# Storing bf16 weights from their slots and reading them back, in a two-layer streaming-encoder kernel

### Which function is being tuned?

```python
for i in range(DEPTH):                      # DEPTH = 2
    mod = silu(c) @ ada_w[i] + ada_b[i]     # adaLN: shift, scale, gate, twice
    sh_m, sc_m, g_m, sh_f, sc_f, g_f = jnp.split(mod, 6, axis=-1)
    h = modulate(rms_norm(x, norm_gains[i, 0]), sh_m, sc_m)
    h = short_conv_mixer(...) if i == 0 else chunked_rel_attention(...)
    x = x + g_m[:, None, :] * rms_norm(h, norm_gains[i, 1])
    h = modulate(rms_norm(x, norm_gains[i, 2]), sh_f, sc_f)
    h = (silu(h @ w_gate) * (h @ w_up)) @ w_down          # 1024 -> 2816 -> 1024
    x = x + g_f[:, None, :] * rms_norm(h, norm_gains[i, 3])
```

### What was edited?

ffn0's 17 FFN units join the list STREAM, so that they have places in the HBM tensor wbf. SyncE stores each from its slot as bf16 (`keep_w`) during ffn0 tiles 1 to 3, at every third gate/up pair, six in a tile and five in the last. For ffn0 tile 4 SyncE's `load_w` reads them back into the ring, where GpSimd cast them again. Attention's first k item, the first bias loads and every reuse of such a slot wait for the stores. The background casts of layer 1 at adaLN items become 20 instead of 14; the other five are issued during attention tile 1.

```diff
@@ constants @@
-STREAM = SECOND
+STREAM = SECOND + AGAIN
...
-    if name in STREAM_AT or name in AGAIN and tile == RESIDENT:
+    if name in SECOND or name in AGAIN and tile == RESIDENT:
         return name, tile
@@ TensorE: unit(), kq() @@
-            if name not in STREAM_AT:
+            if key[1] is None:
                 w.wait_ge(self.w_cast[s], key)
             else:
                 w.wait_ge(self.w_load[s], key)
...
+            if item == ("k", 0, 0):
+                for name in AGAIN:
+                    w.wait_ge(self.w_bf[STREAM_AT[name]], name)
@@ freed() @@
         w.wait_ge(self.mm, item)
+        if before[1] is None and before[0] in AGAIN:
+            w.wait_ge(self.w_bf[STREAM_AT[before[0]]], before[0])
@@ GpSimd @@
-            if key[0] not in STREAM_AT:
+            if key[1] is None:
                 before = LOADS.before[key]
...
-            if i < 14:
+            if i < 20:
                 at = late[i + 4]
-            elif i < 23:
-                at = ("S", 1, 24 + 4 * (i - 14))
             else:
-                at = ("S", 2, 8 * (i - 23))
+                at = ("S", 1, 16 + 8 * (i - 20))
@@ SyncE @@
+        def keep_w(name):
+            key = (name, None)
+            s = LOADS.slot[key]
+            nk, width = shape_of(name)
+            i = STREAM_AT[name]
+            w.wait_ge(self.w_cast[s], key)
+            e.dma_start(out=self.wbf[i, :, 0:nk * width], in_=self.slots[s][:, 0:nk * width]).then_inc(self.w_bf[i].sem, self.w_bf[i].add(name))
...
                 w.wait_ge(self.mm, ("u", ("ffn0", RESIDENT - 1), JC - 1))
+                for name in AGAIN:
+                    w.wait_ge(self.w_bf[STREAM_AT[name]], name)
...
-            if key[1] is not None and key[0] in STREAM_AT:
+            if key[1] is not None:
                 work.append((LOADS.last[LOADS.before[key]], 3, n, load_w, (key,)))
...
+        for i, name in enumerate(AGAIN):
+            work.append((AT[("u", ("ffn0", 1 + i // 6), 3 * (i % 6) + 1)], 4, i, keep_w, (name,)))
```

More of the change, by code:

```diff
@@ L615, in signals @@
         self.w_load = [c("w_load%d" % s, 16) for s in range(RING)]
-        self.w_bf = [c("w_bf%d" % i, 16) for i in range(len(SECOND))]
+        self.w_bf = [c("w_bf%d" % i, 16) for i in range(len(STREAM))]
         self.bias_in = [c("bias_in%d" % i, 16) for i in range(NBIAS)]
```

### What does the profiler show before the change?

How to read it: one execution, slowest core, us unless ns; L and a number is a source line. 1 busy time by engine, 2 the same in 40 slices (tenths; PEclk the granted TensorE clock), 3 DMA queues, 4 the chain that set the end, 5 groups by cost and what they waited for, 6 DMA issues and landing times. The chain is left out here.

```text
span 1939.9 us, 30547 instructions; the slowest of 8 cores (1926.9 to 1939.9 us)
## 1 busy us (share of the span) xinstructions
PE 1848.2 (95%) x12240; PEld 932.9 (48%) x12240; DVE 980.7 (51%) x1908; ACT 798.3 (41%) x1551; POOL 197.3 (10%) x410
## 2 busy tenths in 40 slices
PE   2999999989999999999999979999999999999998
PEld 1554444434444444444554535555455554554443
DVE  0566656423333334322664525765477547885532
ACT  3544554322322223243454433655546535544311
POOL 2001112101111010011010110000200002000100
PEclk8999999989999999999999989999999999999999
DMA  9958989956777776369799999524674447542851
GB/s 178 187 148 175 227 191 197 213 117 136 119 135 140 122 160 188 87 207 169 138 160 147 174 252 264 193 104 138 235 255 174 136 153 254 184 139 103 269 193 60
DMA packets 85493, 330.86 MB, mean 171 GB/s; under 512 B 7652, under 2 KB 7782, under 8 KB 69480
## 3 DMA queue, kind: packets, MB, share of 16 engines
q1 hardware_dynamic: 53720, 235.05, 36.8%
q0 software_dynamic: 31632, 93.85, 32.8%
HBM read 384.98 MB, written 63.44 MB: 231 GB/s over the span
## 5 line engine op out<-in xcount | busy, mean ns | idle before, releaser
L803 PE MATMUL ps<-hT,slot 128*128 128x512 bf16 x4512 | 1019.5, 381 | 11.2 <-DMA slot<-wunits 6.0
L803 PEld LDWEIGHTS ps<-hT,slot 128*128 128x128 bf16 x4512 | 426.0, 98 | 500.7 <-issue 7.8
L836 PE MATMUL ps<-slot,act 128*128 128x512 bf16 x1840 | 417.7, 382 | 4.8 <-DVE tres L1240 3.3
L1053 ACT ACTIVATE P<-z,stats 128x640 bf16<-128x640 f32 x256 | 212.1, 828 | 336.6 <-DVE stats L1270 269.4
L836 PEld LDWEIGHTS ps<-slot,act 128*128 128x128 bf16 x1840 | 175.3, 98 | 206.5 <-issue 5.0
L1240 DVE TENSOR_TENSOR tres<-ps,G 128x512 f32<-128x512 f32 x144 | 99.3, 691 | 285.8 <-ACT junk L1025 252.4
L1035 ACT ACTIVATE th<-ps 128x512 f32<-128x512 f32 x198 | 116.6, 589 | 298.4 <-PE ps L803 298.3
L1193 DVE SCALAR_TENSOR_TENSOR th<-th,ps 128x512 f32<-128x512 f32 x198 | 135.8, 686 | 191.0 <-ACT th L1035 190.3
L1270 DVE CUSTOM_DVE_ANT_0 z<-ps,bias 128x640 f32<-128x640 f32 x256 | 209.0, 817 | 29.1 <-PE ps L881 20.5
L1025 ACT ACTIVATE junk<-ps 128x512 bf16<-128x512 f32 x144 | 85.8, 596 | 243.1 <-PE ps L836 240.7
L1278 DVE COPY PT<-ps 128x640 bf16<-128x640 bf16 x256 | 124.5, 486 | 114.0 <-PE ps L891 113.4
(11 more groups left out here) (83 smaller groups left out, 1144.6 us busy)
## 6 DMA issues: line engine op xcount, KB each, us to landing
slot<-wbf SPq DMA_DIRECT2D x96, 1024.0 KB, 7.7
x<-x SPq DMA_DIRECT2D x139, 512.0 KB, 6.5
slot<-wunits POOLq DMA_DIRECT2D x28, 1024.0 KB, 19.5
wbf<-wlater POOLq DMA_DIRECT2D x23, 1024.0 KB, 16.3
bias<-bias_t SPq DMA_DIRECT2D x64, 320.0 KB, 5.4
slot<-wlater POOLq DMA_DIRECT2D x16, 1024.0 KB, 28.0
x<-xa SPq DMA_DIRECT2D x28, 512.0 KB, 12.1
x<-wunits POOLq DMA_DIRECT2D x24, 512.0 KB, 7.8
```

The lines of the kernel that those rows point to most:

```text
L803: ins = e.matmul(ps[:, bank, :], lhsT=W[:, kc, c0:c0 + 128], rhs=hT[:, kc, :], start=(kc == 0), stop=(kc == KC - 1))
L836: ins = e.matmul(ps[:, bank, :], lhsT=lhsT, rhs=W[:, j - j0, :], start=(j == 0), stop=(j == last - 1))
L1053: e.activation(out=self.P[:, i % 3, :], in_=self.z[:, i % 2, :], func=AF.Exp, bias=self.st(96 + i % 3), scale=-1.0, accum_out=self.st(104 ...
```

### What were the times without the change?

| what | us |
|---|---|
| median of 3 runs | 1943.41 (1939.66 to 1944.47) |
| profiled execution, its own time | 1939.66 |
| its span (core 1, the slowest; all: 1926.9 to 1939.9) | 1939.9 |
| TensorE busy | 1848.2 (95%) |
| VectorE, ScalarE, GpSimd busy | 980.7, 798.3, 197.3 |
| TensorE waits for `slot<-wbf`, core 1 | 8.4 + 4.6 |
| the same on core 7 | 6.3 + 3.6 |
| TensorE waits for `x<-wunits` (adaLN), core 1 / core 7 | 9.5 / 3.1 |
| TensorE waits for VectorE's PT, core 1 | 9.4 |
| first wait, for the first activations | 29.8 |
| HBM read, written | 384.98 MB, 63.44 MB |

### Did it help?

Slower: a run takes 0.92% more time than it did.

The changed kernel takes 1959.05 us (median of 4 runs, 1953.97 to 1964.9) against 1942.18 us before (4 runs, 1939.66 to 1944.47). The ratio is 1.0092, 95% interval 1.0072 to 1.0112: it is slower by 0.9%, where 1931 us was forecast. The profiled execution took 1958.78 us; its slowest core is again core 1, with a span of 1956.9 us (all cores: 1932.2 to 1956.9). A few executions of the experiments, in which all four cores of a die ran at a lower granted clock and took longer, are left out; the times are medians of the others.

The account below looks back on a forecast made before the run. TensorE was taken to bound the kernel, losing time only where weights come late. From 1943.4 us, 14 us of attention waits won and 2 us of new FFN waits gave 1931 us, range 1923 to 1941.

Parts of the forecast that it names:

- TensorE sets the time and loses it only where weights come late: Whole kernel: TensorE is busy 1848.2 of 1939.9 us; the change removes no matmul and can only give back such waits.
- TensorE's waits for such weights at the end of attention tile 1 go, worth 14 of 16 us: End of attention tile 1: waits for slots read back from wbf, with slower matmuls behind, cost 16 us; 14 counted won.
- the relief of 107 us of DMA time: Between about 870 and 1200 us: fewer casts, more reads, 107 us less DMA time, so reads land early.
- A DMA share near one: Before the attention tile 1 wait: DMA engines busy all the time, share 1.02 then 0.97, read as filling that stretch.
- The stores are done before attention: Layer 0's FFN: stores wait for nobody and are long done before attention; 53 us of stores are added.
- The cost in the FFN, 1 to 3 us: Layer 0's FFN: 53 us of stores and 43 us of casts more in about 380 us; 1 to 3 us new waits.
- The strongest way to a slower kernel: adaLN units late in most of eighteen places, 1 us or more each, clock falling after: about 1952 us; slower 0.08.

### Why was the prediction wrong?

The main cause: in layer 0's FFN of tile 3 the change puts five stores of bf16 units and six background casts where before there was neither. Together they make the casts of the adaLN units land 18.9 to 22.7 us after issue (medians of the eight cores), when TensorE needs one every 17.7 us in the gate/up part and there is one buffer. TensorE waits, and its clock is lower behind each wait. With only the bytes of those five stores taken out, the first matmul of attention's v projection, called the start of attention below, came back from 875.2 to 857.5 us (845.0 before the change), and the kernel took 1940.2 instead of 1959.1 us. Starts of attention are medians of the eight cores of one profiled execution.

- **TensorE sets the time and loses it only where weights come late: right, as far as core 1 shows.** Its 33.9 us lost up to the start of attention are 22.4 us of waits for adaLN casts, and 11.5 us more for the same matmuls. The 16.9 us won after it are 13.0 us of waits for weights read back from HBM, and 3.9 us more, most of it the slower matmuls behind those waits.
- **TensorE's waits for such weights at the end of attention tile 1 go, worth 14 of 16 us: right.** From the start of attention to the end, the median core took 1088.7 us before and 1074.3 us after, 14.4 us less.
- **The reason given for that, the relief of 107 us of DMA time: more than was needed.** The size came out right without it. With the stores and read-backs and no casts moved, the same stretch took 1074.1 us; with the six casts moved and the 17 units still cast twice, 1072.1 us. Either half takes away the whole wait, and the other had nothing left to win there. A DMA share near one was also no sign of the wait: with the stores and read-backs alone it was still 1.00 and 0.93 on core 1 between 980 and 1210 us, and the wait there was 0.9 us instead of 13.0.
- **The stores are done before attention: right.** On core 1 the last was issued at 768.4 us and none took more than 47.5 us to land; TensorE never waited for one.
- **The cost in the FFN, 1 to 3 us: the step that failed.** It was 30.2 us on the median core (845.0 to 875.2). The prediction summed the added DMA time into a share of about 0.9 in the second and third tile and more in the fourth. It named the 18 us in which an adaLN cast has to land, with a background cast ahead of it, but set no landing time against them: the 1 to 3 us were taken, not worked out. The shares came out as said (0.91 in both tiles, 0.94 in the fourth, which is tile 3), and they don't tell the wait. On core 1 a share of 0.90, in the kernel with tile 3's stores made small, went with a median landing of 12.3 us and no wait in tile 3; 0.92, with the six casts moved and no stores, with 17.3 us and 4.2 us of waits; 0.94, in the full change, with 22.7 us and 15.1 us of waits. Before the change the landing in this stage was 6.8 us.
- **The two additions do not simply add.** The stores and read-backs alone moved the start of attention by 5.3 us and the moved casts alone by 7.2 us, 12.5 together; both at once moved it by 30.2. The rest, 17.7 us (equal to the period by chance), appears only where both run in tile 3, and goes with the bytes of that tile's stores. Alone, each keeps the median landing on every core below the period of 17.7 us (at most 12.8 and 17.3 us), and together they cross it.
- **The strongest way to a slower kernel was the one that came**, with only 0.08 of chance for slower. It was pictured as a microsecond or more in most of the eighteen places where an adaLN unit is used (1952 us). It came as five new waits of 3.1 to 5.9 us on core 1, three of them in tile 3, 22.4 us, and 11.5 us of slower matmuls behind them.

The Trainium skill, "DMA: Bandwidth & Descriptors", section "Issuing engines are not separate DMA queues", says that transfers started from SyncE and from GpSimd end up on the same 16 DMA engines and interleave. The traces fit this: stores issued by SyncE went with longer landings of GpSimd's adaLN casts on core 1, 8.1 instead of 6.8 us without the moved casts, and 22.7 instead of 17.3 us with them.

The Trainium skill, "TensorE: Matmul & The Clock Gate", section "What's actually happening", has two levels of the clock, 1.2 and 2.4 GHz, the lower one after idling. The trace agrees, with 0.50 of full speed in the 6 us behind a wait of 5.89 us.

What stays open: whether the adaLN cast was held up by the engines' own time, by HBM, or by the background cast ahead of it in GpSimd's queue. The runs show what lengthens its landing, not which of these carries it. Much of a landing in this stage is not the transfer's own bytes: the same cast took 6.8 us before the change, and stores of 16 KB, in the kernel where tile 3's were made small, took 17.8 us (medians, core 1).

### What carries over to other kernels?

Where a transfer has one buffer and is issued when the last one has been used, compare its time to landing with its period, not the mean DMA share with one. Here a median landing of 17.3 us against a period of 17.7 us cost 4.2 us of waits in one tile, and 22.7 us cost 22.6 us, clock included. Before work is moved off a stretch with a stall, try its parts one by one: here each of two parts, the stores with the read-backs and the six moved casts, took away the whole stall, so the second was paid for and won nothing. The six moved casts alone took 1932.8 us against 1941.7 us before, where the full change took 1959.1. And count the clock with a wait: behind each of the new waits of 3.1 to 5.9 us TensorE lost another 1.4 to 2.8 us, by the time from that item to the next against the same time before (22.4 us of new waits, 33.9 us lost, on core 1).

### What was not expected?

- The price of the two additions: 5.3 us (stores and read-backs) and 7.2 us (six casts moved) apart, 30.2 us together, within the same 380 us.
- A DMA share of 1.00 over 120 us with a wait of 0.9 us behind it (stores and read-backs alone), and one of 0.94 with 15.1 us of waits (the full change).
- The cores of one kernel spread widely in the same stage: with the stores and read-backs alone the start of attention lay between 838.1 and 863.9 us, while from there to the end the cores agree within 5.6 us (1072.7 to 1078.3). The kernel's time is that of the slowest, so such waits cost more than the median core shows: in that execution the median core took 1923.9 us and the slowest 1939.0 us.
